# Moving the gate and memory projections of a three-branch encoder layer from the delta-rule stage into the prepare stage

## The chip, the cores and the metric

One Trainium2 chip, all 8 cores running the same program on different data. The metric is the device time of the slowest core in microseconds (us). Engines: TensorE (PE), VectorE (DVE), ScalarE (ACT), GpSimd (POOL) and SyncE (SP), which here only issues DMAs.

## The reference, cut to what matters

One layer over a prompt of 1024 tokens and, per core, one sample of 16 tokens, in fp32. The normed input goes through one combined projection into three mixers and three gate blocks; the memory (256 tokens) is projected to K and V for the cross attention that follows.

```python
xn = rmsnorm(x, norm_mix[l])
lru_x, lru_y, swa_p, rw, gl = jnp.split(xn @ w_in[l], IN_SPLITS, axis=-1)   # gl: 3 * 1024 gate columns
oA = rg_lru(...) * gelu(lru_y)        # branch A
oB, kb, vb = attend(...)              # branch B, windows of 128
oC, shift, S = rwkv_mix(rw, ...)      # branch C, delta rule
gates = jax.nn.sigmoid(gl.reshape(Bx, T, N_BRANCH, D_MODEL) + b_gate[l])
merged = sum(gates[:, :, n] * (o @ w_branch[l, n]) for n, o in enumerate((oA, oB, oC)))
x = x + merged @ w_out[l]
mk_p, mv_p = mem_kv(mem_prompt, norm_mem[l], w_mem_kv[l])   # rmsnorm(mem) @ w_mem_kv
x = x + cross_attn(rmsnorm(x, norm_x[l]), mk, mv, w_xq[l], w_xo[l])
x = x + conv_ffn(rmsnorm(x, norm_ffn[l]), ...)
```

The two products that move are `gl` (for the 146 columns that a core owns: 2 of halo, 128 of the prompt, 16 of the sample) and `mem_kv`.

## The kernel before, in words

Every core keeps activations with features on the 128 partitions and tokens along them, and weights as tiles of 128 x 8 x 128 (512 KB each). The stages follow each other with a barrier of all engines between them; semaphores order everything inside.

1. **inproj** (`stage_in_projection`): the input projection without the gates, three products for each (`Units`, line 210), whose results go to a DRAM scratch `z`.
2. **prepare** (`stage_prepare`, lines 908 to 1366): for 12 units x (3 chunks of up to 384 tokens by 4 blocks of 128 features) it computes decays, keys and rates of the delta rule, turns v, k and b to token-major tiles, and stores `features` and `tokens` to scratch. An order written out by hand in 45 slots h sets everything: unit x has its rates on PE (`rate_loras`) in slot `LORA_AT[x]`, its sums and keys on DVE in slot `BODY_AT[x]` = 6 + 3x, its decays on ACT one slot later, `mixed` on DVE (with `spread_and_bonus` on PE) two slots later, and the turns of k and b four slots later. Every engine walks through the same slots in the same order. PE's small products share three PSUM banks in turn (`TURNS`, `work_free`). The windows of branch B (`PromptWindows`, `SampleWindows`) are interleaved in every third slot and use four more banks: two for scores, `turned_bank` and `weighted_bank`. `norm_sums` is the eighth.
3. **delta** (`stage_delta`, lines 1521 to 2180): the chunked delta rule, tile by tile of 128 tokens. TT = 9 tiles (tile 0 is the sample's, 16 tokens), rounds r = 0 to 10: round r inverts tile r and takes the state through tile r - 1. A round's inverse starts with `grams` on PE, `copy_gram` on ACT (line 1706), `first_inverse` on DVE (two masks, lines 1824 and 1826, and two transposes, line 1813), and then doubles in five levels: `off_times_t` on PE, `copy_z` on ACT, `merge` on PE, `merge` and `turn` on DVE. Only tiles 0, 7 (`HALO_TILE`, two columns) and 8 (`LAST`) have outputs.
   Between these products stands the **aside** (class `Aside`, lines 1385 to 1509): 24 units of gate columns, one of the memory's sums of squares, 16 of memory K/V. A unit is 8 products into one PSUM bank (the bank `OUT` that the delta rule's own outputs use later), cut into parts: a gate part is two products, another one product. `PLACES` gives how many parts stand at each of 12 places of a round, 32 in all, in rounds 0 to 7 until the 232 parts are done. `products` (PE, line 1491) waits for the emptying of the unit before, `empty` (DVE, lines 1501, 1503 and 1509) scales the result into `gates` or `mem_kv`; `scale_x` and `scale_mem` (ACT) prepare the operands. Weights come through a ring of 6 tiles, loaded on POOL's queue (line 1433); x and the memory come on SP's.
4. **late** (`stage_late`): gating, output projection, cross attention and FFN over the 146 own columns, all through one product line (2472), with weights in a ring of 14 tiles. The first 6 are the aside's ring again: they are loaded when round `HALO_TILE + 1` begins and the aside is done.

## Time and profile before

| | us |
|---|---|
| median of 3 runs | 1048.31 |
| lowest and highest | 1036.38, 1057.09 |
| the profiled execution's own time | 1050.17 |
| its span (first to last instruction of core 7, the slowest) | 1048.6 |
| spans of the eight cores | 1021.6 to 1048.6 |

All rows shown are of core 7 unless they say otherwise. "Busy" is the time in which an engine executed something; matmuls overlap in the pipeline, so PE's busy time of a group can be somewhat over its share of the clock. The clock is the one granted to TensorE, 1.00 for 2.4 GHz and 0.50 for 1.2 GHz.

### The profile page before, as it was taken

Reading aid. Unit: us, or ns where it says so; the run is one execution under the profiler, and the core shown is the slowest. Engines: PE = TensorE matmul, PEld = TensorE weight load, DVE = VectorE, ACT = ScalarE, POOL = GpSimd, SP = SyncE. Lnnn points to the kernel's source line nnn. Section 1 sums busy time; section 2 is a strip of 40 time slices with the busy share of each in tenths; the row PEclk is TensorE's granted clock in tenths of the full one; section 3 lists DMA queues with packets and bytes.
Section 4 is the critical chain, followed back from the end, with each engine's and each line's share of the span. In section 5 each row is a group of like instructions: output and inputs, shape, how many; then the busy total and the mean of one; then the engine's idle time right before and its main releaser. Section 6 shows DMA issues by size and latency. Waiting matters only on the chain. (4 is left out here: it accounts for less than half of the span.)

```text
span 1048.6 us, 24752 instructions; the slowest of 8 cores (1021.6 to 1048.6 us)
## 1 busy us (share of the span) xinstructions
PE 881.4 (84%) x9077; PEld 781.3 (75%) x9077; DVE 489.6 (47%) x1115; ACT 321.1 (31%) x656; POOL 141.9 (14%) x317
## 2 busy tenths in 40 slices
PE   5999999996547666088999999997777998999996
PEld 4898989895413333077888888886757988999996
DVE  3466565664517668023345544545433222377701
ACT  5425150513268874013121111111134111332201
POOL 0000101010001112214133312222000000022200
PEclk9888888997766665559999999988858995999999
DMA  8133333334164554664634442223107990788750
GB/s 252 44 106 65 110 66 110 65 110 65 54 156 141 181 180 143 195 210 122 192 109 131 124 115 89 63 73 121 58 16 233 325 351 15 230 264 265 245 194 27
DMA packets 92293, 147.10 MB, mean 140 GB/s; under 512 B 22352, under 2 KB 62928, under 8 KB 91664
## 3 DMA queue, kind: packets, MB, share of 16 engines
q1 hardware_dynamic: 83808, 114.74, 37.6%
q0 software_dynamic: 7936, 28.64, 8.2%
q10 hardware_dynamic: 432, 2.14, 0.7%
q8 instruction: 76, 1.25, 0.5%
q14 instruction: 41, 0.34, 0.1%
HBM read 121.04 MB, written 24.57 MB: 139 GB/s over the span
## 5 line engine op out<-in xcount | busy, mean ns | idle before, releaser
L210 PE MATMUL inproj_dense<-x_hi,win_win_hi 128*128 128x384 f32 (+2 forms) x432 | 137.8, 334 | 12.1 <-DVE x_lo L605 12.1
L210 PE MATMUL inproj_dense<-x_lo,win_win_hi 128*128 128x384 f32 (+2 forms) x432 | 135.5, 329 | 0.0
L210 PEld LDWEIGHTS inproj_dense<-x_hi,win_win_hi 128*128 128x128 f32 x432 | 91.5, 212 | 12.8 <-issue 12.4
L210 PE MATMUL inproj_dense<-x_hi,win_win_lo 128*128 128x384 f32 (+2 forms) x432 | 86.9, 332 | 5.8 <-DVE win_win_lo L183 5.8
L210 PEld LDWEIGHTS inproj_dense<-x_lo,win_win_hi 128*128 128x128 f32 x432 | 91.3, 211 | 0.3
L1711 ACT COPY delta_off_times_inverse<-delta_inverse 128x256 f32<-128x256 f32 (+1 forms) x86 | 31.0, 360 | 186.5 <-PE delta_inverse L1942 183.5
L210 PEld LDWEIGHTS inproj_dense<-x_hi,win_win_lo 128*128 128x128 f32 x432 | 74.6, 213 | 6.7 <-issue 6.6
L2472 PE MATMUL late_dense<-late_x_scaled,late_weights 128*128 128x146 f32 x544 | 68.9, 287 | 0.0
L1692 POOL TENSOR_TENSOR delta_off_blocks<-delta_gram,delta_squares 128x512 f32<-128x512 f32 (+1 forms) x43 | 58.0, 1378 | 80.7 <-ACT delta_gram L1706 80.7
L2472 PEld LDWEIGHTS late_dense<-late_x_scaled,late_weights 128*128 128x128 f32 x544 | 68.2, 189 | 0.0
L1491 PE MATMUL delta_attended<-delta_x_scaled,weights 128*128 128x146 f32 x384 | 62.2, 318 | 6.6 <-DVE gates L1501 4.5
L1491 PE MATMUL delta_attended<-delta_mem_scaled,weights 128*128 128x256 f32 x256 | 65.8, 398 | 0.2 <-DVE mem_kv L1509 0.2
L1491 PEld LDWEIGHTS delta_attended<-delta_x_scaled,weights 128*128 128x128 f32 x384 | 55.7, 210 | 9.3 <-issue 8.0
L179 ACT CAST win_win_hi<-win_win_raw 128x1024 fp32r<-128x1024 f32 x28 | 29.2, 1044 | 105.5 <-PE inproj_dense L210 89.5
L1847 DVE TENSOR_TENSOR delta_inverse_t<-delta_merge,delta_inverse_t 128x256 f32<-128x256 f32 (+1 forms) x86 | 33.9, 394 | 58.4 <-PE delta_merge L1942 57.9
L1942 PE MATMUL delta_inverse<-delta_inverse_left,delta_off_blocks 64*64 64x64 f32 (+1 forms) x1328 | 50.5, 223 | 8.2 <-DVE delta_inverse_left L1813 6.0
L1942 PEld LDWEIGHTS delta_inverse<-delta_inverse_left,delta_off_blocks 64*64 64x64 f32 (+1 forms) x1328 | 44.9, 137 | 16.6 <-issue 15.5
L1942 PE MATMUL delta_merge<-delta_inverse_t,delta_off_times_inverse 64*64 64x64 f32 (+1 forms) x1328 | 53.9, 223 | 2.1 <-issue 1.4
L1491 PEld LDWEIGHTS delta_attended<-delta_mem_scaled,weights 128*128 128x128 f32 x256 | 46.2, 191 | 7.6 <-issue 0.3
L1942 PEld LDWEIGHTS delta_merge<-delta_inverse_t,delta_off_times_inverse 64*64 64x64 f32 (+1 forms) x1328 | 48.2, 136 | 3.2 <-issue 2.9
L183 DVE TENSOR_TENSOR win_win_lo<-win_win_raw,win_win_hi 128x1024 fp32r<-128x1024 f32 x28 | 34.1, 1218 | 20.8 <-ACT win_win_hi L179 20.8
L1813 DVE STREAM_TRANSPOSE delta_inverse_left<-delta_inverse_t 128x256 f32<-128x256 f32 (+1 forms) x86 | 37.2, 440 | 8.1
(317 smaller groups left out, 1551.0 us busy)
## 6 DMA issues: line engine op xcount, KB each, us to landing
win_win_raw<-in_w_in SPq DMA_DIRECT2D x28, 512.0 KB, 5.1
late_weights<-in_w_up SPq DMA_DIRECT2D x26, 512.0 KB, 4.7
weights<-in_w_in POOLq DMA_DIRECT2D x24, 512.0 KB, 4.6
weights<-in_w_up SPq DMA_DIRECT2D x18, 512.0 KB, 4.7
weights<-in_w_mem_kv POOLq DMA_DIRECT2D x16, 512.0 KB, 4.5
scratch_z<-inproj_mixed SPq DMA_DIRECT2D x9, 520.0 KB, 5.9
scratch_features<-prepare_a_b_k_r POOLq DMA_DIRECT2D x8, 576.0 KB, 4.8
delta_B_K<-scratch_features SPq DMA_DIRECT2D x16, 256.0 KB, 4.9
```

Source lines behind the costliest of these rows:

```text
L179: act.copy(self.hi[j % 2][:], self.raw[j % 2][:]).then_inc(self.rounded, 1)
L183: dve.tensor_tensor(self.lo[j % 2][:], self.raw[j % 2][:], self.hi[j % 2][:].bitcast(F32), ALU.subtract).then_inc(self.rest, 1)
L210: mm = pe.matmul(self.bank(u, banks), w[j % 2][:, k, :], x[:, k, col:col + n], start=(i == 0), stop=(i == len(products) - 1), skip_group_c ...
L1491: mm = pe.matmul(self.out(u), left, right, start=(k == 0), stop=(k == KD - 1), skip_group_check=True)
L1692: pool.tensor_tensor(both_of(O_[:, i], t), both_of(G, t), square(f"off{n}", t, within(t)), ALU.mult).then_inc(S("O"), 1)
L1711: act.copy(side_of(Zm, g, t), side_of(compact(INV), g, t)).then_inc(S("Z_copied"), 1)
L1813: return dve.transpose(flat_heads(Tm[blocks, SIDES[g]]), flat_heads(W[t % 2][blocks, SIDES[g]]))
L1847: ins = tt(w, side_of(compact(MERGE), g, t), w, ALU.add)
L1942: mm_ = lambda *a, **k: pe.matmul(*a, skip_group_check=True, **k)
L2472: mm_ = lambda *a, **k: pe.matmul(*a, skip_group_check=True, **k)
```

## The change

The class `Aside` moves in front of `stage_prepare` and takes slots for rounds: two parts at each of three places in a slot, from slot 3 on. It has one bank of its own; for that the windows' turned and weighted banks become one (`weighted_bank = turned_bank`), with a wait more in `PromptWindows.turn`. Its ring has 7 tiles, and SP loads them (POOL before). `scale_mem` is spread over slots 4 to 11, one k in each. In delta every call of the aside goes, and with it the wait of tile 7's outputs for it. The late stage's ring grows from 14 to 17 tiles, and 17 instead of 6 of its tiles are loaded early, spread over rounds 1 to 7. `branches()` becomes `project()`, which ends before prepare, so that the space of the input projection's operands can be given to what lasts. Only the cores of the edits stand below; `Aside.scale_x`, `Aside.products` and `Aside.empty` are otherwise as before.

```diff
@@ PromptWindows
-        self.slot_stored = [env["shared"].sem(f"chunk_stored{i}") for i in range(2)]
+        self.slot_stored = [st.sem(f"chunk_stored{i}") for i in range(2)]
...
         if c:
             pe.wait_ge(S("probs_t"), c)
+            pe.wait_ge(S("attended"), c)
@@ class Aside
-    PLACES = [2, 4, 0, 2, 4, 4, 0, 4, 4, 4, 0, 4]
+    PLACES = [2, 2, 2]
+    START = 3
...
-        for r in range(HALO_TILE + 1):
+        for h in range(self.START, slots):
...
     def out(self, u):
-        return self.bank[:, 0:NO if self.units[u][0] == "gate" else NMEM]
+        return self.banks[u % len(self.banks)][:, 0:NO if self.units[u][0] == "gate" else NMEM]
...
-    def scale_mem(self, act):
-        act.wait_ge(S("mem_in"), 16)
-        for k in range(KD):
-            act.activation(self.squares[:, k], self.mem[:, k], ACT.Square).then_inc(S("mem_squared"), 1)
-        for k in range(KD):
+    def scale_mem(self, act, k):
+        if k == 0:
+            act.wait_ge(S("mem_in"), 16)
+        act.activation(self.squares[:, k], self.mem[:, k], ACT.Square).then_inc(S("mem_squared"), 1)
             act.wait_ge(S("mem_squared"), k + 1)
             act.activation(self.mem[:, k], self.mem[:, k], ACT.Copy, scale=V[:, at:at + 1]).then_inc(S("mem_scaled"), 1)
...
-            if first == 0 and u:
-                pe.wait_ge(S("aside_emptied"), u)
+            if first == 0 and u >= len(self.banks):
+                pe.wait_ge(S("aside_emptied"), u - len(self.banks) + 1)
@@ stage_prepare
-        score_banks, turned_bank, weighted_bank = [bank(f"score_bank{i}") for i in range(2)], bank("turned_bank"), bank("weighted_bank")
+        score_banks, turned_bank, aside_banks = [bank(f"score_bank{i}") for i in range(2)], bank("turned_bank"), [bank(f"aside_bank{i}") for i in range(1)]
+        weighted_bank = turned_bank
...
+        aside = Aside(st, env, io, aside_banks, SLOTS.stop)
@@ sync
-                for x in range(1, RING):
+                load_rkv(1)
+                aside.load_x(sp)
+                for j in range(2):
+                    aside.load(sp, j)
+                for x in range(2, RING):
                     load_rkv(x)
                 prompt.load_sinks(sp)
+                for j in range(2, aside.SLOTS):
+                    aside.load(sp, j)
                 for c in range(NWIN):
                     prompt.load(sp, c)
                 sample.load(sp)
+                aside.load_mem(sp)
                 for h in SLOTS:
...
+                    aside.load_after(sp, h)
@@ scalar
                 for h in SLOTS:
+                    if h == 2:
+                        aside.scale_x(act)
+                    if 4 <= h < 4 + KD:
+                        aside.scale_mem(act, h - 4)
...
+                    aside.root(act, h)
@@ vector
                         mixed(x)
+                    aside.empty(dve, h, 0)
...
                         keys(x)
+                    aside.empty(dve, h, 1)
...
+                    aside.empty(dve, h, 2)
@@ tensor
                         spread_and_bonus(x)
+                    aside.products(pe, h, 0)
                     for x in at(LORA_AT, h - 1):
                         gate_and_norm(x)
                     for x in at(LORA_AT, h):
                         rate_loras(x)
+                    aside.products(pe, h, 1)
...
+                    aside.products(pe, h, 2)
@@ stage_delta
-        aside = Aside(st, env, io, OUT)
...
-                aside.load_x(eng)
...
-                aside.load_mem(eng)
...
+                    if 1 <= r <= HALO_TILE:
+                        for i in range(WEIGHTS_EARLY * (r - 1) // HALO_TILE, WEIGHTS_EARLY * r // HALO_TILE):
+                            src, kt = late_tiles[i]
+                            eng.dma_start(env["weights"][i][:, 0:kt], src).then_inc(S(f"late_weights_in{i}"), 16)
                     if r == HALO_TILE + 1:
-                        eng.wait_ge(S("aside_done"), len(aside.units))
-                        for i, (src, kt) in enumerate(late_units(io)[2][:WEIGHTS_EARLY]):
-                            eng.dma_start(env["weights"][i][:, 0:kt], src).then_inc(S(f"late_weights_in{i}"), 16)
...
-                aside.load_first(pool)
...
-                    aside.load_after(pool, t)
...
-                    if b == HALO_TILE:
-                        pe.wait_ge(S("aside_emptied"), len(aside.units))
-                    else:
+                    if b != HALO_TILE:
                         pe.wait_ge(S("o"), before - 1)
@@ Stream
-    SLOTS = 14
+    SLOTS = 17
@@
-WEIGHTS_EARLY = 6
+WEIGHTS_EARLY = 17
+ASIDE_RING = 7
@@ hybrid_stream_step
-        branches(nc, env, io)
-        env["weights"] = [hold(f"weights{i}", [P, KD, P]) for i in range(WEIGHTS_EARLY)]
+        project(nc, env, io)
+        env["x"], env["gates"], env["kv"] = hold("x", [P, KD, NO]), hold("gates", [P, Z_N - Z_G, NO]), hold("mem_kv", [P, 2 * KD, NMEM])
+        env["weights"] = [hold(f"weights{i}", [P, KD, P]) for i in range(ASIDE_RING)]
+        stage_prepare(nc, env, io)
+        env["weights"] += [hold(f"weights{i}", [P, KD, P]) for i in range(ASIDE_RING, WEIGHTS_EARLY)]
```

## Rows read from the trace of the kernel before

**Rows 1.** The page: PE's busy tenths and its clock in 40 slices of 26.2 us.
```profile
PE   5999999996547666088999999997777998999996
...
PEclk9888888997766665559999999988858995999999
```

**Rows 2.** Stretches of core 7: busy us (xcount) by engine, clock, DMA share, GB/s.
```profile
293.90:421.50 127.60, 85.31 (x325) 42.93 (x325) 80.80 (x171) 90.36 (x188) 18.61 (x40) 0.62 0.53 156
421.50:446.80 25.30, 0.00 (x0) 0.03 (x1) 0.00 (x0) 0.00 (x0) 4.05 (x9) 0.50 0.67 202
446.80:483.40 36.60, 31.03 (x304) 28.50 (x304) 8.17 (x26) 5.21 (x16) 5.19 (x10) 0.72 0.64 195
483.40:521.00 37.60, 35.21 (x649) 32.33 (x648) 15.58 (x36) 10.68 (x29) 11.30 (x13) 1.00 0.56 167
521.00:559.40 38.40, 35.98 (x677) 33.69 (x676) 18.26 (x43) 7.20 (x19) 11.30 (x13) 1.00 0.39 120
...
658.80:691.70 32.90, 32.76 (x609) 27.97 (x608) 16.03 (x34) 5.47 (x13) 7.08 (x5) 1.00 0.18 47
691.70:724.40 32.70, 27.70 (x596) 24.89 (x596) 15.06 (x33) 5.47 (x13) 7.06 (x5) 0.84 0.17 49
724.40:756.50 32.10, 23.59 (x656) 22.38 (x656) 15.18 (x31) 5.63 (x14) 7.07 (x5) 0.89 0.45 145
...
792.00:1048.60 256.60, 241.56 (x1820) 236.96 (x1820) 97.19 (x353) 60.83 (x159) 24.82 (x132) 0.94 0.67 218
```

**Rows 3.** The same stretches, line 1491 (the aside's products) alone; columns PE, PEld.
```profile
446.80:483.40 36.60, 24.88 (x128) 22.77 (x128) 0.72 0.64 195
483.40:521.00 37.60, 18.64 (x129) 16.44 (x128) 1.00 0.56 167
...
658.80:691.70 32.90, 16.19 (x65) 11.42 (x64) 1.00 0.18 47
691.70:724.40 32.70, 5.30 (x17) 3.29 (x16) 0.84 0.17 49
```

**Rows 4.** Timeline, start of round 6, all engines: start us, us, instruction, [idle before].
```profile
658.80 0.69 PE L1942 MATMUL delta_inverse<-delta_AR,delta_B_K 64*64 64x64 f32 x32
658.98 0.42 DVE L1509 TENSOR_TENSOR mem_kv<-delta_attended,delta_mem_rs 128x256 f32<-128x256 f32 x1 [0.64 <-PE delta_attended L1491]
...
662.89 0.77 DVE L1813 STREAM_TRANSPOSE delta_inverse_left<-delta_inverse_t 128x256 f32<-128x256 f32 x2
...
663.70 1.15 PE L1942 MATMUL delta_inverse<-delta_inverse_left,delta_off_blocks 64*64 64x64 f32 x32
```

**Rows 5.** Timeline of PE in round 7: the first level's products.
```profile
698.42 1.18 PE L1942 MATMUL delta_inverse<-delta_inverse_left,delta_off_blocks 64*64 64x64 f32 x32
```

**Rows 6.** Round 7 on core 0, then on core 4; columns as in rows 2.
```profile
676.00:704.30 28.30, 22.98 (x593) 20.68 (x592) 14.88 (x33) 5.48 (x13) 7.06 (x5) 1.00 0.19 55
...
678.30:709.80 31.50, 26.14 (x597) 23.38 (x598) 15.11 (x33) 5.46 (x13) 7.06 (x5) 0.89 0.17 50
```

**Rows 7.** Timeline of PE in round 0: a unit that follows another at once.
```profile
475.44 2.23 PE L1491 MATMUL delta_attended<-delta_x_scaled,weights 128*128 128x146 f32 x16 [0.68 <-DVE gates L1501]
```

**Rows 8.** Timeline of DVE in prepare: first and last instruction of one `mixed`.
```profile
319.01 0.55 DVE L1252 TENSOR_TENSOR prepare_a_b_k_r<-prepare_a_b_k_r,prepare_growth 128x384 f32<-128x384 f32 x1
...
321.51 0.56 DVE L1259 TENSOR_TENSOR prepare_a_b_k_r<-prepare_a_b_k_r,prepare_growth 128x384 f32<-128x384 f32 x1
```

**Rows 9.** One stretch at the start of prepare, every engine, clock, DMA.
```profile
290.00:300.00 10.00, 6.06 (x14) 1.38 (x14) 0.44 (x3) 3.58 (x7) 0.00 (x0) 0.50 1.00 270
```

**Rows 10.** Timeline: SP's and PE's first instructions of prepare, then of delta.
```profile
285.57 0.33 SPq L1006 DMA_DIRECT2D prepare_lora_in<-scratch_z  x1
...
293.94 1.65 PE L1293 MATMUL prepare_work<-prepare_lora_in,prepare_w_a 64*128 64x384 f32 x4 [14.17 <-DMA prepare_g<-in_g]
...
428.24 0.62 SPq L1419 DMA_DIRECT2D x<-in_xt  x1
...
446.80 0.38 PE L1942 MATMUL delta_inverse<-delta_AR,delta_B_K 64*16 64x16 f32 x15 [26.06 <-DMA delta_B_K<-scratch_features]
```

More of the change, by code:

```diff
@@ L932, in stage_prepare @@
         gate, bonus = two("gate", [P, TC]), sb("bonus", [P, TC])
-        prompt = PromptWindows(ws, env, io, score_banks, turned_bank, weighted_bank)
-        sample = SampleWindows(ws, env, io, score_banks)
         UNITS = NTC * KM
@@ L942, in stage_prepare @@
         SLOTS = range(START, BODY_AT[UNITS - 1] + 6)
+        aside = Aside(st, env, io, aside_banks, SLOTS.stop)
+        prompt = PromptWindows(ws, env, io, score_banks, turned_bank, weighted_bank)
+        sample = SampleWindows(ws, env, io, score_banks)
         STEP_AT = {START + 4 + 3 * w: w for w in range(14)}
@@ L1739, in _ @@
                         copy_gram(t)
-                    if r == 0:
-                        aside.scale_x(act)
-                    if r == 1:
-                        aside.scale_mem(act)
                     if b == 0:
@@ L1752, in _ @@
                         copy_z(t, 0)
-                    aside.root(act, r, range(0, 3))
                     if serial:
@@ L1760, in _ @@
                         copy_z(t, 1)
-                    aside.root(act, r, range(3, 5))
                     if norm:
@@ L1765, in _ @@
                         copy_z(t, 2)
-                    aside.root(act, r, range(5, 7))
                     if nl > 3:
                         copy_z(t, 3)
-                    aside.root(act, r, range(7, 9))
                     if b == LAST:
@@ L1778, in _ @@
                         copy_z(t, 4)
-                    aside.root(act, r, range(9, 12))
                     if b == HALO_TILE:
@@ L1915, in _ @@
                         merge(t, 1)
-                    aside.empty(dve, r, 5)
-                    aside.empty(dve, r, 6)
                     if serial:
@@ L1937, in _ @@
                         normalise(HALF)
-                    aside.empty(dve, r, 11)
             @block.tensor
@@ L2113, in _ @@
                         grams(t)
-                    aside.products(pe, r, 0)
                     if serial:
@@ L2118, in _ @@
                         sample_start()
-                    aside.products(pe, r, 1)
                     if nl and has_out(t):
@@ L2129, in _ @@
                         off_times_t(t, 0)
-                    aside.products(pe, r, 2)
                     if serial:
@@ L2140, in _ @@
                         merge(t, 0)
-                    aside.products(pe, r, 3)
                     if nl:
@@ L2144, in _ @@
                         off_times_t(t, 1)
-                    aside.products(pe, r, 4)
                     if serial:
@@ L2151, in _ @@
                         merge(t, 1)
-                    aside.products(pe, r, 5)
                     if nl:
                         off_times_t(t, 2)
-                    aside.products(pe, r, 6)
                     if serial:
@@ L2161, in _ @@
                         merge(t, 2)
-                    aside.products(pe, r, 7)
                     if nl > 3:
                         off_times_t(t, 3)
-                    aside.products(pe, r, 8)
                     if serial:
@@ L2171, in _ @@
                         merge(t, 3)
-                    aside.products(pe, r, 9)
                     if nl > 4:
                         off_times_t(t, 4)
-                    aside.products(pe, r, 10)
                     if serial:
@@ L2179, in _ @@
                         merge(t, 4)
-                    aside.products(pe, r, 11)
 class Stream:
-    SLOTS = 14
+    SLOTS = 17
     def __init__(self, st, tiles, parts_of, early):
```

199 lines of the change are left out of this document (92 added, 107 removed).

## The prediction

> **What bounds the kernel now.** Read the page's 40 slices first: the reader sees PE at nine tenths from the start to 280 us, then seven slices of four to eight tenths with a clock row of 5 and 6 (prepare), one slice near zero (the change of stage), and nines again (delta and late) [rows 1]. The chain of waits on the page follows only the late stage, so the stages were cut out with the windows view instead [rows 2]. Prepare runs 127.6 us from its first product, with PE busy 85.3 of it at a mean clock of 0.62, ACT 90.4 and DVE 80.8: no engine is full; its chain of ACT and DVE steps paces it. Then 25.3 us pass with no product. Rounds 3 to 6 of delta take 33 us each and PE is busy 32.8 of 32.9 at clock 1.00: there PE is the bound. Half of that is the aside: its line alone is busy 16.2 us in round 6 [rows 3]. Late is PE-bound too, 241.6 of 256.6 us.
>
> So the change takes work out of a stage that PE bounds and puts it into one that it doesn't. The question is how much room prepare has, and how fast delta can run with its own chain alone.
>
> **Delta: what leaves.** The aside is 232 parts: 96 of gate units, 8 sums, 128 of memory units. Rounds 0 to 6 hold 32 each, round 7 the last 8. 32 gate parts are 18.6 us (round 1), 32 memory parts 16.2 (round 6) [rows 3], so at full clock the whole is 3 x 18.6 + 4.25 x 16.2 = 125 us. Not all of it comes back, since the products behind it wait for DVE and ACT. In round 6 the first level's products start 4.9 us into the round, at 663.70, and DVE's transposes that they need end at 662.89 + 0.77 = 663.66 [rows 4]: the six parts ahead of them hid a wait, and taking them out wins nothing there.
>
> Round 7 is the model of a round without the aside. It has 8 parts, of which 6 are under that wait and 2 (2 x 0.5 = 1.0 us) are not. Its first level starts 6.7 us in, at 698.42 [rows 5], 1.8 later than in round 6, because tile 7 also has output products. On core 0 it takes 28.3 us at clock 1.00 [rows 6]. A bare round is then 28.3 - 1.0 - 1.8 = 25.5 us against 16.6 us of PE work in it (32.76 - 16.19), so the chain bounds it. Round by round, at full clock:
> - Round 0: 36.6, of which the aside is 24.9 at a mean clock of 0.72; 11.7 is left. Its levels then wait for each other, an estimate of 2.3 more: 14. Gain 22.6.
> - Round 1: 37.6; a bare round and about 3 us of the sample tile's steps, 28.5. Gain 9.
> - Round 2: 38.4; a bare round and 2 us of the first piece's mean and variance, 27.5. Gain 11.
> - Rounds 3 to 6: 33.1 to 25.5, four times. Gain 30.
> - Round 7: gain 3. Round 8 holds no aside, 32.1 us, unchanged.
>
> Together 76. But the clock: core 4 ran the same round 7 in 31.5 us with 0.89 granted, 3.2 longer; five cores of eight were like it, and core 7 had 0.84 and 32.7. Bare rounds will meet this again and again, and the slowest core sets the time. I take half of 3.2 in each of six rounds, 10 us: delta gives back 66. Bounds: 85 (no clock loss, and the sample's and piece's steps all hidden) and 55 (every round like core 4's).
>
> The Trainium skill (TensorE: Matmul & The Clock Gate, section HAM oscillation — how this bites in real kernels) holds that short idles between bursts keep the array warm and only long ones cool it. By that, bare rounds, whose idles are near 1 us, would keep 2.4 GHz and give 76. The rows of round 7 disagree on five cores, so it only feeds the faster rival.
>
> **The change of stage.** Delta's first product comes 18.6 us after SP's first DMA (428.24 to 446.80); prepare's came 8.4 after (285.57 to 293.94) [rows 10]. Ahead of tile 0's loads stand x on SP and six weight tiles on POOL's queue, 0.6 + 3.1 MB; both leave. I take 9; bounds 0 (the many small pieces of tile 0's features are the limit) and 10 (as prepare).
>
> **Prepare: what comes.** PE first. Its own 85.3 us at a mean clock of 0.62 are about 85.3 x 0.62 = 53 us at full clock (43 if all of it had run at 0.5). With 125 of aside PE has 178 us to do in a stage that lasted 127.6: the room was 42 us of idle and some 32 of slow clock, and 125 is 50 more than both. So PE becomes the bound, and prepare can't lengthen by less than about 40 us. On top of it:
> - One bank now takes all 41 units, and each unit's first product waits until DVE has emptied the one before (that was so in delta too, where DVE had little before it). Where nothing lies between them that idles PE 0.68 us [rows 7]. DVE's emptying now stands behind `mixed` or `keys` in its queue; one `mixed` is 3.1 us long (319.01 to 322.07) [rows 8]. Behind the waiting product are `gate_and_norm`, `rate_loras` and the transposes, all needed by ACT. About half the boundaries have 0.5 to 0.9 us of PE work between them that covers the round trip. Every other mixing slot pays some 1.5 (3.1 and the emptying, less two parts and the rates). I take 0.5 for the 24 gate units and 0.3 for the other 16: 17 us. Bounds 5 and 56 (1.4, nearly half a `mixed`, each).
> - The start. SP's queue gets x, seven weight tiles and, last of all, the memory's 1 MB. ACT waits for the memory at the head of slot 4, with `squares(2)` and `rates(2)` behind it, and PE's `gate_and_norm(2)` behind those. From 285.6 SP now has some 9.3 MB to bring before it is in; at 270 GB/s, with the DMA share at 1.00 in that stretch [rows 9], that is 34 us, 320. Before, ACT was in slot 4 by the end of that stretch. PE has 14 parts to do meanwhile, at half clock some 15 us. That leaves about 9 idle, and 2 for the clock: 11. Bounds 3 and 25.
> - After the last part, in slot 41, the last unit's transposes and stores: 2.
>
> ACT's extra steps (round 1, which has the memory's 16 activations, shows ACT 10.7 against 5.5: some 5 us, and fewer for x) and DVE's 40 emptyings at 0.42 at most [rows 4], 17 us, lie inside the longer stage: DVE would have 98 us of 208 and ACT about 102. They cost nothing as long as PE stays behind them; if PE were not the bound, they would be worth up to 22. SP now also waits on `aside_done` at the end of each slot, ahead of the next stores and of `load_rkv`; loads run five units ahead and the ring holds seven tiles, so nobody is late: 0, bound 10. The 20.5 MB of weights on top of 156 GB/s x 127.6 us = 19.9 MB need 150 us at 270 GB/s, under 208: hidden.
>
> Prepare: 178 + 17 + 11 + 2 = 208 us against 127.6, plus 80. Bounds: 178 + 5 + 3 - 10 (own work at 43) = 176, plus 48, and 178 + 56 + 25 + 2 = 261, plus 133, if both upper ends come together.
>
> The merged turned/weighted bank adds a wait of turn(c) for collect(c - 1), two slots of steps apart: 0. Late: seventeen tiles come during delta in place of six at its end. Late's PE is busy 241.6 of 256.6 us already and its idle time sits at its head and at the softmax, so 0; the loads themselves find room, the DMA share being 0.18 and 0.17 in rounds 6 and 7 [rows 2].
>
> **Sum.** 80 - 66 - 9 = +5. The profiled execution took 1050.2 us (span 1048.6), so 1055; it stood 1.9 over the median of the runs shown, 1048.3, so I forecast **1053 us**, no change within what a measurement of this kernel tells apart, about 2%.
>
> **The rivals.**
> - Faster, 1020 (chance 0.26). The aside in prepare keeps the clock up and finds its units emptied, 178 + 5 + 3 = 186 us, plus 58; bare rounds hold clock 1.00 as on core 0, 76, and the start of delta gives 10: -28, from 1050.2 and less 1.9 it is 1020. For it: three cores did hold 1.00 in round 7. Against: DVE is busy two thirds of prepare and stands in the way of a single bank.
> - Slower, 1090 (0.32). The single bank. If a unit's boundary costs 1.4 in place of 0.43 on average, prepare grows by 39 more, to 1092, say 1090. It decides from 0.8 per boundary on: that is 16 us more and passes 2%. For it: `mixed` and `keys` are 3.1 us each and fill DVE in two slots of three. Against: a slot grows from 3 to nearly 5 us, so DVE is mostly done with them when PE's unit ends.
> - No change (0.42), of which the forecast is the middle; its own range is 1035 to 1069. That the change doesn't do what it says is no rival: the products stand in prepare's queue by the diff.
> The 0.26, 0.42 and 0.32 are also the chances of faster by over 2%, within, and slower. The range, 1017 to 1090, reaches to both rivals.
>
> **What would show it.** After: prepare from its first product to its last about 208 us with PE busy over 170 and clock above 0.9; rounds 3 to 6 at 25 to 29 us, PE busy under 0.7 of them in idles of about 1 us; round 0 near 14; first product of delta 9 to 10 us after SP's first DMA; late unchanged. Wrong, if prepare stays under 190 or passes 230, if the bare rounds run at half clock throughout (over 31 us), or if PE waits for DMA in prepare.

## The result, and the profile after

The changed kernel takes 1105.6 us (median of 4 runs, 1103.4 to 1119.4) against 1047.5 for the kernel before (4 runs), ratio 1.0605, 95% interval 1.0531 to 1.0679: 58 us slower. Ratios, here and below, are formed from the runs in the faster of the program's two states alone, so this one is not the quotient of the two medians. The forecast was 1053 and its range ended at 1090.

Where it went, averaged over the eight cores of the two profiled executions (us, worked out from the traces). Prepare is cut at TensorE's first and last product of it, delta runs from its first product to late's first, and late from there to the core's last instruction:

| stage | before | after | difference | forecast |
|---|---|---|---|---|
| prepare | 126.8 | 242.5 | +115.7 | +80 |
| change of stage | 25.4 | 13.3 | -12.1 | -9 |
| delta | 344.1 | 289.4 | -54.7 | -66 |
| late | 254.8 | 271.7 | +16.9 | 0 |

The page of the slowest core, 5 (slices of 27.9 us):

```profile
PE   5989999986356878978386667766859998999996
...
PEclk9988888898578998989658988888867885889998
```

In prepare PE now has the digits 5 to 9, mostly 7 to 9, where it had 4 to 7 [rows 1], and delta, further right, has mostly sixes and sevens where it had nines; the clock row has mostly 8s there, and again at the start of late, where the kernel before had mostly 9s.

Core 7, the fastest, cut into stages: prepare, the change of stage, rounds 0, 1, 3, 6 and 7 of delta, and late; then one bare round (a round without the aside) of core 1. Columns are as in [rows 2]; rounds are cut, here and below, where ACT starts to copy their grams.

```profile
274.12:515.66 241.54, 188.21 (x981) 139.23 (x981) 96.31 (x213) 101.07 (x213) 17.82 (x39) 0.89 0.57 176
515.66:529.30 13.64, 0.05 (x4) 0.08 (x5) 0.00 (x0) 0.67 (x4) 2.00 (x4) 0.58 0.39 96
531.03:543.17 12.14, 7.69 (x196) 6.93 (x199) 5.51 (x18) 1.47 (x8) 1.41 (x3) 0.50 0.74 217
543.17:572.71 29.54, 24.67 (x537) 22.58 (x534) 13.35 (x28) 5.15 (x14) 7.05 (x5) 0.68 0.32 93
602.60:632.44 29.84, 22.46 (x569) 21.58 (x560) 14.45 (x30) 5.47 (x13) 7.06 (x5) 0.83 0.30 95
689.39:716.62 27.23, 19.38 (x559) 18.38 (x551) 14.44 (x30) 5.47 (x14) 7.07 (x5) 0.94 0.37 117
716.62:750.13 33.51, 25.89 (x582) 24.87 (x574) 14.81 (x32) 5.47 (x14) 7.07 (x5) 0.74 0.32 105
814.30:1070.40 256.10, 240.15 (x1820) 235.65 (x1820) 97.24 (x353) 60.85 (x159) 24.50 (x132) 0.94 0.62 196
```
```profile
610.72:636.85 26.13, 18.22 (x569) 17.18 (x560) 14.33 (x30) 5.48 (x14) 7.06 (x5) 1.00 0.39 110
```

Prepare: PE is busy 188.2 of 241.5 us at a clock of 0.89, so 53 us of idle time remain in a stage that was forecast as nearly full. Round 0 has fallen from 35.8 us, cut in the same way, to 12.1. The bare rounds take 27.2 us at a clock of 0.94 and 29.8 at 0.83, with TensorE busy 19.4 and 22.5; the one of core 1 that held 1.00 took 26.1. Late is 256.1 here, as before.

The waits of prepare on core 7 (who waited for whom: us in total, times, longest), and the two large groups of aside products in it (busy, mean ns of one | idle before):

```profile
PE prepare_aside_bank L1008 <- DVE gates L1018: 23.0, 18, 5.8
ACT mem_kv L973 <- DMA prepare_mem_scaled<-in_memt: 20.2, 1, 20.2
PE prepare_aside_bank L1008 <- DVE mem_kv L1026: 14.8, 11, 4.8
PE prepare_norm_sums L1453 <- ACT prepare_squares L1253: 7.8, 1, 7.8
PE prepare_aside_bank L1008 <- ACT prepare_x_scaled L966: 4.6, 1, 4.6
```
```profile
L1008 PE MATMUL prepare_aside_bank<-prepare_mem_scaled,weights 128*128 128x256 f32 x256 | 69.9, 413 | 16.5 <-DVE mem_kv L1026 14.8 <-DVE prepare_mem_rs L1020 1.7
L1008 PE MATMUL prepare_aside_bank<-prepare_x_scaled,weights 128*128 128x146 f32 x384 | 62.6, 313 | 22.7 <-DVE gates L1018 18.1 <-ACT prepare_x_scaled L966 4.6
```

TensorE waits 37.8 us in 29 places for DVE to empty the aside's bank, 1.3 us each. How one such wait is built shows in the timelines of TensorE and DVE:

```profile
308.65 1.44 PE L1453 MATMUL prepare_norm_sums<-prepare_squares,masks 128*8 128x384 f32 x2 [7.81 <-ACT prepare_squares L1253]
...
325.44 4.23 PE L1008 MATMUL prepare_aside_bank<-prepare_x_scaled,weights 128*128 128x146 f32 x16 [5.77 <-DVE gates L1018]
...
330.34 1.24 PE L1008 MATMUL prepare_aside_bank<-prepare_x_scaled,weights 128*128 128x146 f32 x8 [0.67 <-DVE gates L1018]
```
```profile
319.55 2.54 DVE L1376 RECIPROCAL prepare_inverse_norms<-prepare_norms 8x384 f32<-8x384 f32 x1
...
322.02 0.88 DVE L1343 TENSOR_TENSOR_SCAN prepare_decay<-masks,prepare_sw 128x384 f32<-128x384 f32 x1
...
324.87 0.31 DVE L1018 TENSOR_TENSOR gates<-prepare_aside_bank,own_rs 128x146 f32<-128x146 f32 x1 [0.17 <-DVE prepare_a_b_k_r L1362]
```

The emptying at 324.87 takes 0.31 us, but stands behind the reciprocal of the norms (2.5 us) and a whole `sums` and `keys`, and TensorE, which has nothing else in its queue that it may pass to, idles 5.8 us. Where DVE is free the same round trip costs 0.67 (the row at 330.34). The first row is the memory's wait: ACT sat at the head of slot 4 until the memory had landed, and the norm sums behind it came 7.8 us late.

Late on the slowest core, first and second part:

```profile
839.10:1000.00 160.90, 155.26 (x971) 150.10 (x972) 46.38 (x155) 38.44 (x102) 7.31 (x40) 0.77 0.61 186
1000.00:1117.90 117.90, 107.81 (x851) 107.59 (x850) 51.08 (x199) 22.41 (x57) 17.18 (x92) 0.95 0.57 172
```

The products are the same as before; the granted clock is 0.77 over the first 160.9 us (0.81 where TensorE is never idle) and 0.95 after. Six of the eight cores had it, cores 6 and 7 did not and took 256 us. The next section's kernels have the same late code as this one or as the kernel before, and all eight cores of every one took 247 to 261 us there; so late's 17 us are a lower clock in this execution, not a cost of the change. It was also the longest of the four, 1119.4 us beside 1103.4 to 1106.6; whether late ran at the lower clock in the other three is not shown. Without late the stages give 115.7 - 12.1 - 54.7 = +49 us.

### The profile page after: what moved, and what is told of

Its sections match the earlier page's. It is cut to its first block and busy times, and to the rows that moved or that the text cites. A ratio compares the mean times of both kernels' runs of the same rounds, so it can differ in the third digit from the quotient of the medians.

```text
span 1117.9 us, 24741 instructions; the slowest of 8 cores (1070.4 to 1117.9 us)
## 1 busy us (share of the span) xinstructions
PE 898.3 (80%) x9077; PEld 813.7 (73%) x9077; DVE 490.1 (44%) x1115; ACT 323.4 (29%) x657; POOL 120.4 (11%) x277
## 5 line engine op out<-in xcount | busy, mean ns | idle before, releaser
L2445 PE MATMUL late_dense<-late_x_scaled,weights 128*128 128x146 f32 x832 | 114.9, 305 | 0.0
L2445 PEld LDWEIGHTS late_dense<-late_x_scaled,weights 128*128 128x128 f32 x832 | 114.6, 206 | 0.0
L210 PEld LDWEIGHTS inproj_dense<-x_hi,win_win_hi 128*128 128x128 f32 x432 | 91.4, 212 | 12.6 <-issue 12.0
L1929 PE MATMUL delta_inverse<-delta_inverse_left,delta_off_blocks 64*64 64x64 f32 (+1 forms) x1328 | 62.2, 243 | 44.4 <-DVE delta_inverse_left L1812 39.2
L1929 PEld LDWEIGHTS delta_inverse<-delta_inverse_left,delta_off_blocks 64*64 64x64 f32 (+1 forms) x1328 | 55.0, 154 | 51.0 <-issue 50.9
L1008 PEld LDWEIGHTS prepare_aside_bank<-prepare_x_scaled,weights 128*128 128x128 f32 x384 | 55.0, 206 | 39.8 <-issue 39.8
L1008 PE MATMUL prepare_aside_bank<-prepare_mem_scaled,weights 128*128 128x256 f32 x256 | 69.6, 412 | 16.5 <-DVE mem_kv L1026 14.8
L1008 PE MATMUL prepare_aside_bank<-prepare_x_scaled,weights 128*128 128x146 f32 x384 | 62.5, 313 | 25.2 <-DVE gates L1018 19.3
L1008 PEld LDWEIGHTS prepare_aside_bank<-prepare_mem_scaled,weights 128*128 128x128 f32 x256 | 49.2, 205 | 31.3 <-issue 25.5
L179 ACT CAST win_win_hi<-win_win_raw 128x1024 fp32r<-128x1024 f32 x28 | 29.3, 1045 | 105.0 <-PE inproj_dense L210 96.0
L2445 PE MATMUL late_dense<-late_hidden,weights 128*128 128x146 f32 x352 | 44.0, 287 | 0.0
L2445 PEld LDWEIGHTS late_dense<-late_hidden,weights 128*128 128x128 f32 x352 | 43.9, 189 | 0.0
```

Source lines behind the costliest of these rows:

```text
L179: act.copy(self.hi[j % 2][:], self.raw[j % 2][:]).then_inc(self.rounded, 1)
L210: mm = pe.matmul(self.bank(u, banks), w[j % 2][:, k, :], x[:, k, col:col + n], start=(i == 0), stop=(i == len(products) - 1), skip_group_c ...
L1008: mm = pe.matmul(self.out(u), left, right, start=(k == 0), stop=(k == KD - 1), skip_group_check=True)
L1929: mm_ = lambda *a, **k: pe.matmul(*a, skip_group_check=True, **k)
L2445: mm_ = lambda *a, **k: pe.matmul(*a, skip_group_check=True, **k)
```

## The experiments

All ratios are to the kernel before, timed on the same chip beside it. Stage times are averages of the eight cores, as in the table above.

**1. The memory's scaling later.** Theory: ACT's wait for the memory holds up prepare. Rival: TensorE makes it up.

```
-                    if 4 <= h < 4 + KD:
-                        aside.scale_mem(act, h - 4)
+                    if 10 <= h < 10 + KD:
+                        aside.scale_mem(act, h - 10)
```


> The changed kernel with one thing moved: ScalarE's scaling of the memory (the part that waits for the memory's DMA) starts at slot 10 of prepare instead of slot 4; the sums that need it come at slot 19. Theory: that wait (20.2 us on core 7, 24.4 us on core 5) holds back ScalarE's squares and with them TensorE, which shows 7.8 us before the norm sums and 5.8 us at a gate unit behind it, so prepare (first to last product) falls from 241.5 us to 228 to 232. Rival: TensorE makes the wait up later, because DVE's emptyings set the pace; then the same idle time appears in other waits and prepare stays at 238 to 243. Delta and late unchanged in both.

Prepare 231.9 us, 10.6 less; delta 291.0, late 256.1; ratio 1.0442 (1.0367 to 1.0517). The theory holds. With the 10.6 us put back it would stand at 1.054, inside the changed kernel's interval, as an estimate.

**2. Two banks.** Theory: the single bank's 38 us of waits go. Rivals: they only move; or the shorter ring of work banks costs more.

```
-        NORMS, TURNS = bank("norm_sums"), [bank(f"work{i}") for i in range(3)]
+        NORMS, TURNS = bank("norm_sums"), [bank(f"work{i}") for i in range(2)]
...
-  aside_banks = [bank(f"aside_bank{i}") for i in range(1)]
+  aside_banks = [bank(f"aside_bank{i}") for i in range(2)]
```


> The changed kernel with two banks for the aside's units instead of one; the second is taken from the ring of work banks, now two instead of three. Theory of the single bank: 38 us of TensorE's idle time in prepare are waits for DVE to empty the one bank (23.0 for the gates, 14.8 for the memory's units on core 7); with two they go and prepare falls from 241.5 us to 205 to 212, with TensorE busy about 185. Rival: the two engines meet anyway at prepare's own steps (DVE's mixed waits for TensorE's spread, ScalarE's copies for its turns), so that the idle time moves to other lines: prepare 228 to 240. A second rival, the shorter ring of work banks makes it slower: above 243. Delta and late unchanged.

Core 7's prepare and what is left of the waits on the bank:

```profile
279.03:488.19 209.16, 177.31 (x981) 135.54 (x981) 95.91 (x213) 100.77 (x213) 17.49 (x39) 0.90 0.68 204
```
```profile
PE prepare_aside_bank L1008 <- DVE gates L1018: 4.3, 1, 4.3
```

Prepare 207.9 us, 34.6 less; ratio 1.0192 (1.0115 to 1.0269). Of 37.8 us of waits one of 4.3 is left. The first rival was right in part: TensorE's other idle time on core 7 grew by 12 us, from 15.5 (53.3 - 37.8) to 27.6 (209.16 - 177.31 - 4.3). Its busy time fell, from 188.2 to 177.3, as did its busy time at the lower clock level, from 36.5 to 25.7 us (from the clock's record in the traces). A third work bank was worth less than a second one for the aside.

**3. Both.** Do the two costs add up? (Edits 1 and 2 together; run twice.)

> The changed kernel with both mends: two banks for the aside (work banks three to two), and the scaling of the memory from slot 10 on. If the two costs stand apart, as 241.5 to 231.8 us and 241.5 to 207.8 us alone say, prepare takes 197 to 200 us and the whole 1040 to 1048 us, ratio 1.00 to 1.01. Rival, they overlap (the wait for the memory was partly the wait that the second bank removed): prepare 203 to 208 us, ratio 1.015 to 1.02.

> The same kernel as both, whose timed runs were left unclear. Its profiled run has prepare at 197.3 us on the average of the cores, delta at 286 us, and 1037.1 us in all. Theory (the two mends together give back all but the lower clock of the bare rounds): ratio 0.995 to 1.01. Rival, a cost that the profiled run did not show: ratio 1.015 to 1.03.

```profile
274.25:469.92 195.67, 176.75 (x981) 135.49 (x981) 96.10 (x213) 100.66 (x213) 17.50 (x39) 0.93 0.73 217
```

Prepare 197.3 and, run again, 198.3 us: 10.6 + 34.6 = 45.2 had been taken off 242.5 one by one, and 45.2 and 44.2 came off together. They add up. The time: the first time one run took 1037.1 us and three about 1061, and no ratio came of it; the second gave 1.0121 (1.0078 to 1.0164), between my two ranges (up to 1.01, and from 1.015). So the two mends give back 5 of the 6 per cent, and the kernel is still no faster than before: the 71 us that prepare still costs eat up delta's 55 and the change's 12, and the time is the slowest core's (core 6 of the second run: prepare 203.6, delta 297.9 at a clock of 0.71; like core 7 it had a level of 0.81 for parts of both stages, which the other six cores had not).

**4. The bare rounds and the clock.** Theory: rounds without the aside are long because the clock falls. Rivals: the chain through ACT, DVE and GpSimd sets them at any clock; TensorE's own time does. Products that nobody reads are added behind 11 steps of rounds 1 to 6: three at each (warm3), one at each (warm1).

```
+        def fill(pe, r):
+            if 1 <= r < HALO_TILE:
+                for _ in range(3):
+                    pe.matmul(OUT[:, 0:NO], mask("ones"), env["x"][:, 0], start=True, stop=True, ...)
```


> The changed kernel, and in rounds 1 to 6 of delta three products of 146 columns that nobody reads behind each of 11 steps of TensorE (33 a round, about 5.2 us at the full clock, no wait, no transfer). Theory of the clock: the bare rounds take 28.5 to 30.5 us instead of 25.5 because their idle time lets the granted clock fall (0.78 over delta, 0.90 in the kernel before); with the filler it rises to 0.95 or more and the rounds take 27 to 28.5 us although TensorE has more to do. Rival, the rounds are held by the chain through ScalarE, DVE and GpSimd at any clock: the filler sits in the idle time and the rounds stay at 29 to 30. Rival, TensorE's own time is the length: the rounds grow by 4 to 5 us, to 33 to 35.

> As warm3, with one product behind each of the 11 steps of rounds 1 to 6 instead of three (11 a round, 1.7 us at the full clock). warm3 brought the clock to 1.00 and a round of 32.0 us, so 26.8 plus its own 5.2. If that is a sum (a bare round at the full clock takes 26 to 27.6 us, each product of the filler its own time), rounds 3 to 6 take 28 to 28.8 us at a clock of 0.95 to 1.00, below the 29.5 that the bare rounds take at 0.83. Rival: so little filler does not change the clock, and the rounds take 30.5 to 31.5 at 0.8 to 0.88.

Round 4 of core 0, first with three, then with one:

```profile
640.61:672.48 31.87, 28.60 (x607) 25.74 (x610) 14.45 (x30) 5.46 (x13) 7.07 (x5) 1.00 0.28 91
```
```profile
650.30:683.29 32.99, 27.31 (x563) 24.03 (x566) 14.44 (x30) 5.46 (x13) 7.06 (x5) 0.84 0.28 88
```

With 33 products all 32 rounds 3 to 6 of the eight cores stood at 1.00 and 31.9 to 32.2 us: longer than the bare 29.4 and in none of my three ranges; the theory had the clock right and the length (27 to 28.5) wrong. The ratio was 1.0705 (1.0615 to 1.0795). With 11 the clock was 0.84 to 0.89 in 28 of 32 and the round 31.9 to 33.9; over all 32 it was 32.6 on average, longer than with three times the filler (32.0). The two that held 1.00 took 29.3 and 29.9. The kernel ran once, in 1112.2 us, and has no ratio. The theory of warm1 missed and its rival had the clock but not the length: eleven products neither raised the clock nor cost their own 1.7 us alone, but 3.2 in all. What the runs do show is that the same round, at the same count of products, is 3 to 4 us shorter at 1.00 than at 0.85. The bare rounds of three kernels (this one, mem_later, two_banks, rounds 3 to 6, 96 rounds) say it without filler: 26.1 and 27.6 us at 1.00, 27.1 to 30.0 at 0.94, 28.1 to 29.6 at 0.88, 28.2 to 31.3 at 0.82 to 0.84, 29.4 to 32.3 at 0.72 to 0.79. Where the clock falls shows in TensorE's timeline. The first level of rounds 3, 5 and 6 in the changed kernel (core 7), of round 4 in warm1 (core 0) and of round 5 in aligned (experiment 7, core 4): start, length, the same 32 products, and the idle time ahead of them.

```profile
606.56 1.97 PE L1929 MATMUL delta_inverse<-delta_inverse_left,delta_off_blocks 64*64 64x64 f32 x32 [3.23 <-DVE delta_inverse_left L1812]
...
664.82 1.97 PE L1929 MATMUL delta_inverse<-delta_inverse_left,delta_off_blocks 64*64 64x64 f32 x32 [3.22 <-DVE delta_inverse_left L1812]
...
693.35 1.15 PE L1929 MATMUL delta_inverse<-delta_inverse_left,delta_off_blocks 64*64 64x64 f32 x32 [3.22 <-DVE delta_inverse_left L1812]
```
```profile
654.26 1.97 PE L1934 MATMUL delta_inverse<-delta_inverse_left,delta_off_blocks 64*64 64x64 f32 x32 [2.51 <-DVE delta_inverse_left L1817]
```
```profile
596.33 1.15 PE L2074 MATMUL delta_inverse<-delta_inverse_left,delta_off_blocks 64*64 64x64 f32 x32 [0.99 <-DVE delta_inverse_left L1945]
```

Behind 3.2 or 2.5 us of idle time they took 1.97 us in three of these rows, and behind 1.0 us 1.15: in the three the level had fallen from 2.4 to 1.2 GHz. In the fourth, at 693.35, the products still ran at the higher level behind 3.22 us, and the fall came 1.9 us after their start. The idle time is one a round and is TensorE's wait for DVE's transposes, the very wait that the aside's parts behind the grams had covered; it is the longest of the round (the next are 1.3 and 1.1). In the clock's record of the eight cores and rounds 3 to 6 (32 each), a fall begins between 1.3 us before and 2.1 us after the first level's start in 28 rounds of the changed kernel (that idle time is 1.7 to 3.6 us there) and in 30 of warm1 (2.2 to 2.5); there is no fall at all in warm3 (1.2 to 1.5), in aligned (0.5 to 1.3) and in the kernel before (0.0 to 0.1). Warm3 changes both the count of products and this wait, so by itself it doesn't say which decides. Two rounds of mem_units_delta_spread (experiment 6, core 0) part them: round 5 and, from 644.42 on, round 6, with 595 and 596 products. In round 6 a wait of 3.6 us stands elsewhere, ahead of a memory unit, and nothing idles ahead of the first level; the clock falls within that wait:

```profile
614.72:644.42 29.70, 27.98 (x595) 23.43 (x590) 15.08 (x32) 5.46 (x13) 7.60 (x6) 1.00 0.26 76
644.42:680.63 36.21, 30.52 (x596) 24.81 (x590) 15.60 (x33) 5.46 (x13) 7.05 (x5) 0.91 0.15 38
...
645.00:647.80 2.80, 0.28 (x2) 0.00 (x0) 2.48 (x3) 0.01 (x1) 2.58 (x2) 1.00 0.41 82
647.90:654.00 6.10, 5.09 (x39) 3.52 (x40) 2.04 (x5) 0.00 (x0) 4.37 (x4) 0.50 0.40 121
```
```profile
648.91 1.19 PE L1630 MATMUL delta_attended<-mem_scaled,weights 128*128 128x256 f32 x2 [3.63 <-DVE mem_kv L1647]
```

In these rounds the fall goes with the one long wait, not with the count of products in the round.

**5. The change of stage.** Theory: the aside's six weight loads on GpSimd's queue delay delta's first tiles. Rival: it is SP's load of the own columns. Here the kernel before, with

```
-                aside.load_first(pool)
                 pool.wait_ge(S("squares_in"), 16)
+                aside.load_first(pool)
```


> The kernel before with one thing changed: GpSimd issues the aside's first six weight loads behind the arrival of delta's masks instead of ahead of it. Theory: the 25.4 us between the last product of prepare and the first of delta (13.4 us in the changed kernel) come from these 3 MB, which share the queues with delta's first tiles; it falls to 15 to 18 us, and round 0, which needs the weights, grows by 0 to 8 us: ratio 0.988 to 0.998. Rival, it comes from the load of the own columns that SP issues ahead of the first tile: it stays at 23 to 26 us and the ratio is 1.00.

The change of stage and round 0 of core 0, in this kernel and in the one before:

```profile
407.02:422.00 14.98, 0.00 (x1) 0.00 (x0) 0.00 (x0) 0.52 (x2) 1.64 (x4) 0.50 0.49 111
423.83:469.16 45.33, 29.49 (x333) 27.19 (x336) 8.41 (x27) 3.92 (x15) 8.50 (x17) 0.72 0.74 231
```
```profile
405.51:432.50 26.99, 0.03 (x3) 0.06 (x5) 0.00 (x0) 0.52 (x2) 4.79 (x10) 0.50 0.65 196
434.25:468.26 34.01, 29.61 (x333) 27.19 (x336) 8.00 (x26) 3.93 (x15) 5.49 (x11) 0.78 0.65 202
```

The change of stage fell from 25.4 to 15.1 us, and round 0 grew from 34.3 to 45.7, by 11 where I had written 0 to 8: ratio 0.9999 (0.9958 to 1.0041). The loads were the cause of some 10 us of the change of stage, and moving them wins nothing while round 0 needs what they bring. The 12 us of the change are real because the products are gone.

**6. The middle: which part pays?** Theory: gates in prepare, memory units in rounds 1 to 7 of delta. Rival: a product costs its time wherever it stands. Three kernels, each with the late ring as in the kernel before:

```
# gates_prep: prepare, one bank
+    PLACES = [1, 1, 1]        # units: the gates
# gates_prep: delta, from round 1; units: sums and 16 memory units
+    PLACES = [2, 2, 0, 2, 2, 2, 0, 2, 2, 3, 0, 3]
# mem_units_delta: two banks, sums and scaling in prepare as well
+    PLACES = [2, 2, 2]        # delta: [2, 2, 0, 2, 2, 2, 0, 2, 2, 3, 0, 2]
# mem_units_delta_spread: the same, but
+    PLACES = [1, 1, 1]        # and scale_mem from slot 22
```


> Between the two kernels: the 24 gate units in prepare (one bank, one part of a unit at each of three places a slot), the memory's sums and 16 units in rounds 1 to 7 of delta (20 parts a round, about 9 us, where the kernel before had 32 from round 0 on), the late weights' ring as before. Theory: what the change lost is mostly in the second half, the memory's products crowding prepare, and what it won is mostly round 0 (34 to 12.5 us) and the change of stage (25.4 to 13.4 us); the products left in delta hold its clock up and are nearly free. Prepare 165 to 178 us, rounds 1 to 7 at 29 to 31 us, the whole 1000 to 1015 us, ratio to the kernel before 0.96 to 0.975. Rival, a product costs its own time in prepare as well as in delta wherever it stands: prepare 185 to 190 and rounds of 32 to 33 us, the whole 1030 to 1050 us, ratio 0.99 to 1.01.

> Gates and the memory's sums in prepare (two banks, two parts at each of three places a slot, the memory's scaling from slot 10), the 16 memory units in rounds 1 to 7 of delta (19 parts a round, nothing to scale or sum there), the late weights' ring as in the kernel before. Theory: products cost least where they fill idle time of TensorE without a second wait: prepare 156 to 168 us, round 0 13 us, rounds 1 to 6 at 30 to 32 us, delta 298 to 304 us, the whole 990 to 1003 us, ratio 0.955 to 0.97. Rival, a product in prepare costs its own time whatever the banks (62 and 8 us on 127): prepare 185 to 195, ratio 0.985 to 1.0. Slower rival: the rounds with fewer products fall to the lower clock as the bare ones did and take 33 us or more: ratio above 1.

> The same, with one part at each place of prepare's slots instead of two, so that the gates last over 35 of the 45 slots and not over 17 (the memory's scaling from slot 22). Theory of idle time: spread, they fill more of it; prepare 3 to 8 us shorter than with two parts. Rival, the clock: dense, TensorE runs the gates at the full clock, spread it stays near 0.80 as in the run with the gates alone (prepare 182.5 us there); prepare 5 to 15 us longer than with two parts. Delta the same in both.

| kernel | prepare | round 0 | rounds 1 to 7 | delta | ratio |
|---|---|---|---|---|---|
| gates_prep | 182.7 | 13.6 | 29.9 to 38.9 | 314.2 | 1.0175 (1.010 to 1.025) |
| mem_units_delta | 178.8 | 13.9 | 29.7 to 36.8 | 318.4 | 1.0189 (1.0136 to 1.0242) |
| ..._spread | 169.9 | 13.7 | 29.7 to 37.5 | 317.6 | 1.0062 (1.0035 to 1.0089) |

My theory gave 0.96 to 0.975 for gates_prep and 0.955 to 0.97 for mem_units_delta; it was wrong on both sides, prepare and delta, in all three kernels. In prepare the gates cost 56 us with one bank where I had written 38 to 51. Spread out they cost 9 us less than packed, against my own rival of the clock (the memory's scaling moved with them, from slot 10 to slot 22; the two were not tried apart). The halves of prepare on core 0, packed and then spread, say why:

```profile
277.22:370.00 92.78, 78.00 (x487) 60.87 (x487) 34.75 (x84) 49.40 (x110) 3.61 (x8) 0.88 0.81 242
370.00:460.08 90.08, 64.48 (x240) 35.26 (x238) 53.11 (x113) 52.07 (x104) 14.51 (x31) 0.64 0.42 131
```
```profile
280.75:370.00 89.25, 66.87 (x350) 44.83 (x351) 37.45 (x81) 50.95 (x105) 4.33 (x9) 0.81 0.76 225
370.00:451.03 81.03, 67.64 (x377) 49.86 (x375) 49.97 (x116) 51.30 (x109) 13.49 (x30) 0.88 0.59 176
```

Packed, the first half has a clock of 0.88 and the second, which has no gates left, 0.64; spread, both stand above 0.8. In delta the rounds scattered with the same number of parts in each: on core 0 of the spread kernel 29.7 us in round 5 at a clock of 1.00 and 36.2 in round 6 at 0.91 (rows in experiment 4). That pointed to the place where a unit ends.

**7. Units in step with the round.** Theory: a unit in delta costs the wait for its emptying. Rival: fewer products, shorter rounds. The first two memory units go to prepare, the other 14 stand in delta, two a round; then the same products, shifted by one part.

```
# aligned, against mem_units_delta_spread
+    PLACES = [2, 2, 0, 2, 2, 2, 0, 2, 2, 2, 0, 0]
# out_of_step, against aligned
-                n += self.EXTRA.get(r, 0)
+                n += (r, place) == (1, 0)
```


> As mem_units_delta_spread, with the first 2 of the 16 memory units in prepare too, and the other 14 in delta as exactly two units a round, each one's emptying with at least one step of TensorE without parts before the next unit (16 parts a round instead of 19). Theory: the rounds of 33 to 37 us there are those in which a unit's end fell where DVE was late (waits of 3.6 and 1.8 us on its emptying); in step with the round they go, rounds 3 to 7 take 29 to 30.5 us, delta 296 to 304 us, prepare 176 to 182 us, the whole 1005 to 1018 us, ratio 0.97 to 0.985. Rival, a round costs by its products and the clock, not by the place of the ends: rounds 31 to 33 us, delta 310 to 316 us, ratio 0.995 to 1.005.

> As aligned, with one part more at the first place of round 1, so that from there on every unit ends on the first of two parts at a place and the next unit begins right behind it, in the same place; products, loads and the count a round are the same. Theory (what a unit in delta costs is the wait of TensorE for its emptying, when nothing stands between one unit and the next): rounds 3 to 6 go from 28.9 to 29.4 us to 30.5 to 33 us, with TensorE waiting 0.7 us or more on DVE at each of two ends a round, ratio 0.99 to 1.005. Rival, the rounds of aligned are short for their fewer products alone (16 against 19 and 20): they stay at 28.9 to 29.6 us and the ratio at 0.978 to 0.987.

Prepare and round 5 of aligned on core 4; round 5 of out_of_step on core 4, and its waits on the bank over three rounds:

```profile
275.53:444.00 168.47, 139.32 (x757) 99.75 (x757) 89.69 (x199) 102.48 (x214) 17.38 (x39) 0.87 0.74 209
...
592.37:621.29 28.92, 26.54 (x591) 22.38 (x583) 15.18 (x32) 5.47 (x13) 7.07 (x5) 1.00 0.22 64
```
```profile
609.38:640.71 31.33, 27.25 (x603) 22.56 (x606) 15.18 (x32) 5.47 (x14) 7.08 (x5) 1.00 0.19 56
```
```profile
PE delta_attended L1630 <- DVE mem_kv L1647: 6.6, 6, 1.4
```

The theory holds. In step, rounds 3 to 6 take 29.1 us on average at a clock of 1.00, where the changed kernel's bare ones take 29.4 with nothing in them. Shifted by one part they take 31.4 to 31.9, also at 1.00, and TensorE waits twice a round, 1.1 us each time; in aligned no wait on the bank is left in those rounds. Ratios 0.9824 (0.9775 to 0.9873) and 1.0012 (0.9983 to 1.0041). **aligned** is faster than both kernels, and 1.8% faster than the kernel before: prepare 170.6 (+43.8), change of stage 12.6 (-12.8), delta 299.1 (-45.0). Its median was 1021.9 beside 1035.5. The units are not free outside rounds 3 to 6: rounds 0, 1, 2 and 7 take 14.4, 30.3, 33.6 and 34.3 us, where the changed kernel's take 12.5, 29.7, 31.5 and 31.9.

## Why the prediction was wrong, point by point

- **Prepare, PE's own work (178): right in size, in part by luck.** Busy 188.2 on core 7 of the changed kernel, and 176.8 once the two waits are mended (core 1). The forecast meant 178 at full clock throughout; the 176.8 hold 23.6 us at the lower level.
- **The boundaries (17 us, bounds 5 and 56): the step that failed.** The forecast took 0.5 and 0.3 us per unit, on the ground that half of the boundaries have PE work between them to cover the trip. TensorE waited 37.8 us for the bank, and taking the single bank away gave back 34.6 us, 0.86 for each of 40, past the 0.8 that the slower rival named as its point. The rival had the mechanism and its place; its price, 1.4 each, was too high as an average and right for the 29 that waited (1.3). What the forecast missed is that DVE's emptying stands behind a chain, not behind one `mixed`: the norms' reciprocal, `sums` and `keys` together held it 5.8 us at 325.44.
- **The start (11 us): right.** Moving the scaling gave 10.6. The memory was expected at 320 in the time of the kernel before, 34.4 us after the first DMA of prepare; on core 7 ACT's first square of it ran at 306.96, 40.9 after the first DMA at 266.04.
- **Other idle time (2 us): too small, most of all once the waits are mended.** On core 7 of the changed kernel 15.5 us of idle time are not the bank's, the start's among them, where start and end were forecast at 13. With both mends core 1 still has 195.7 - 176.8 = 18.9 us without a product, the longest pieces 3.8 to 4.7: the scaled own columns, the first window's transfer, a copy of ACT and one emptying. "PE becomes the bound" was taken as "PE is never idle".
- Sum on core 7: 188.2 busy + 37.8 for the bank + 15.5 other = 241.5; the forecast was 178 + 17 + 13 = 208. Prepare passed the 230 that the forecast had named as a sign of being wrong.
- **Delta (-66): -54.7.** Round 0, -21.9 of -22.6, and round 1, -8.1 of -9, were right. Round 2 gave 8.3 of 11, and round 7 grew by 1.5 where 3 were to be won (core 7: 33.5 us at 0.74). Rounds 3 to 6 gave 14.8 of 30 and the clock's allowance was 10 over six rounds: a bare round at 1.00 is 26.1 to 27.6 as against 25.5 forecast, and at the clock that they mostly got, 0.83 to 0.88, it is 29.4. The clock's term was mis-sized, 2 to 3 us a round and not 1.7, and the base was 0.6 to 2.1 short. The aside's products, 16.2 us of them a round, had cost only 3.7 us a round: they filled idle time and kept the clock up. (In round 7 of the kernel before, four cores were like core 4, not five; core 7 was slower still.)
- The step behind that: "taking them out wins nothing there" was said of the six parts ahead of the first level, and it was half of it. Taken out, they leave 1.7 to 3.6 us of idle time, and in 28 of 32 rounds the clock falls around its end. The forecast gave the bare rounds idles near 1 us; but for this one they are. The Trainium skill (TensorE: Matmul & The Clock Gate, section HAM oscillation — how this bites in real kernels) holds that long idles cool the array and short ones don't. The rows agree in kind: around most idles of 1.7 us and more a fall begins, and there is none in the three kernels whose idles at this place end at 1.5. The forecast had used that rule for the faster rival on the strength of idles that it hadn't measured.
- **The change of stage (-9): -12.1**, past its bound of 10. **Late (0):** right for the change, as every other kernel's late stage shows; in the profiled execution six cores had the lower clock. How much of the 1.0605 that is stays open, as the other three executions have no trace.
- **The whole.** +80 was +115.7, -66 was -54.7, -9 was -12.1. Of the 44 us between, 35.7 lie in prepare. The chance of 0.32 for the slower rival was too low: the emptying's place in DVE's queue could be read in the order of the slots, and the row of 0.68 that was taken as the price was measured where DVE had nothing else to do.

## What to carry to other kernels

A product moved out of a stage that its engine bounds costs, where it lands, its own time less the idle time it fills, and what it leaves behind loses the cover it gave: price both, and count the clock in both. Before a single PSUM bank is handed between two engines, read what stands in the reader's queue ahead of each emptying, at its longest; a second bank, or unit ends that fall where the reader is free, was worth 35 us in one stage and 2.5 us a round in the other. Work that fills idle time is best in the amount and at the places that leave no hand-over exposed: in rounds 3 to 6 two units a round, in step, were free (29.1 us against 29.4 without them), and over the whole of delta the 14 units cost 9.7 us.

## What the runs showed of the hardware

- A granted clock of 0.81 for whole stretches at full load (the row below, of core 5 of the changed kernel, is one), on some cores and not on others: the projection on cores 6 and 7 of the kernel before and 4 and 5 of the changed one, late on cores 0 to 5. Between 839.1 and 1000 us on core 5 it carried late's products from 0.29 to 0.32 us each. The Trainium skill (TensorE: Matmul & The Clock Gate, section Part 1: The HAM clock gate) names 13/16 of the full clock, a limit on current that takes a whole die. The level agrees, 0.81, but not the reach: here two cores of a die had it while the other two, in the same work, did not.

```profile
965.00:1000.00 35.00, 35.00 (x236) 35.00 (x235) 18.17 (x70) 10.85 (x24) 7.13 (x39) 0.81 0.67 206
```

- 33 products more a round brought the clock of rounds 3 to 6 to 1.00 on every core and 11 did not (0.84 to 0.89), and the round with 11 was the longer one, 32.6 on average against 32.0.
- Through one bank, TensorE idles 0.67 us for DVE's emptying and the way back where DVE is free and nothing stands between (seven of the 18 waits for gate units on core 7).
